# Attention scores of steps 4 and 5 issued together, in a two-layer hybrid encoder

## What was changed

The scores of step 5 are issued right behind those of step 4, between units 12 and 13, into banks 4 and 5; before, they were issued behind unit 13 into banks 2 and 3. The wait of step 5's scores on step 4's exponentials goes. The values of the first sequence now wait until the exponentials of step 5 are done (six steps instead of four). The places of `AM` and `AX` in the order stay.

```diff
-AS_PAIR = 2
+AS_PAIRS = (2, 4)
...
-        if i == AS_PAIR:
+        if i in AS_PAIRS:
             steps += [("AS", i), ("AS", i + 1)]
-        elif 0 <= i < 8 and i != AS_PAIR + 1:
+        elif 0 <= i < 8 and i - 1 not in AS_PAIRS:
             steps += [("AS", i)]
...
         def score_bank(i):
-            return 4 if i == AS_PAIR + 1 else 2
+            return 4 if i - 1 in AS_PAIRS else 2
...
                 pe.wait_ge(pt_done, L * 8 + 4 * b + 4)
-                pe.wait_ge(as_exp, L * 8 + 4)
+                pe.wait_ge(as_exp, L * 8 + AS_PAIRS[-1] + 2)
...
-                if i and i != AS_PAIR + 1:
+                if i and i - 1 not in AS_PAIRS:
                     pe.wait_ge(as_exp, L * 8 + i)
```

## The program it belongs to

```python
def one_block(args):
    i, q_blk = args
    ...
    sc = jnp.einsum("bqhgd,bkhd->bhgqk", q_blk, k_blk).astype(jnp.float32) * scale
    ...
    sc = jnp.where(mask, sc, MASK_VALUE)
    m = jnp.maximum(jnp.max(sc, axis=-1, keepdims=True), sink_b)
    p = jnp.exp(sc - m)
    denom = jnp.sum(p, axis=-1, keepdims=True) + jnp.exp(sink_b - m)
    probs = (p / denom).astype(v_blk.dtype)
    return jnp.einsum("bhgqk,bkhd->bqhgd", probs, v_blk)
```

## The kernel as it stood

| what | number |
|---|---|
| median of three runs | 1280.62 us (1280.45 to 1280.63) |
| profiled execution, its span | 1280.71 us, 1278.9 us |
| TensorE busy, share of the span | 1270.2 us, 99% |
| TensorE, share of the chain that ended last | 96% |
| VectorE, ScalarE, GpSimd busy | 62%, 49%, 11% |
| granted TensorE clock, mean | 0.999 |
| start of one projection matmul to the next (101.11 to 101.34 us) | 0.23 us |
| start of the first sequence's values (line 969), second layer | 737.48 us |

### Profiler output for the unedited kernel

One profiled execution on the slowest core, in us unless ns is written; L12 is line 12 of the kernel. 1 busy time (PEld: TensorE's weight loads), 2 busy tenths in 40 slices (PEclk: granted clock), 3 DMA queues, 4 the chain that ended last, 5 costly groups with the idle time before them and its releaser, 6 DMA issues.

```text
span 1278.9 us, 17033 instructions
## 1 busy us (share of the span) xinstructions
PE 1270.2 (99%) x6956; PEld 1054.0 (82%) x6956; DVE 791.2 (62%) x1063; ACT 622.4 (49%) x943; POOL 140.0 (11%) x137
## 2 busy tenths in 40 slices
PE   9999999999999999999999999999999999999997
PEld 8878778888888888888888787788988888888886
DVE  7998898865444444343379988978664444443425
ACT  6888766445333333311287877653543333332112
POOL 2055410000000000000021652100100000000000
PEclk9999999999999999999999999999999999999999
DMA  5476766323333233433145757663133333334232
GB/s 203 153 172 130 156 128 193 119 83 100 99 99 98 92 94 97 132 99 99 54 133 161 174 116 165 119 204 105 54 126 93 95 97 99 99 99 132 94 96 106
DMA packets 44157, 152.35 MB, mean 119 GB/s; under 512 B 4944, under 2 KB 9456, under 8 KB 42928
## 3 DMA queue, kind: packets, MB, share of 16 engines
q1 hardware_dynamic: 38160, 130.01, 31.9%
q0 software_dynamic: 5920, 21.26, 10.1%
HBM read 142.86 MB, written 6.29 MB: 117 GB/s over the span
## 4 chain that ended last, share of the span: by engine, by line
PE 96%; DVE 2%; DMA 0%; ACT 0%; POOL 0%; issue 0%; SPq 0%; DVEq 0%
PE ps L933 18%; PE ps L935 18%; PE ps L934 18%; PE ps L1143 10%; PE ps L1145 10%; PE ps L1144 10%; PE ps L1013 4%; PE ps L1363 2%; PE ps L1135 1%; PE ps L969 1%; PE ps L1022 1%; PE ps L987 1%; DVE cv L1587 1%; PE ps L1310 1%; PE ps L1347 1%; PE ps L1336 1%
## 5 line engine op out<-in xcount | busy, mean ns | idle before, releaser
L933 PE MATMUL ps<-hhi,whi 128*128 128x512 f32 x1040 | 409.8, 394 | 0.2
L934 PE MATMUL ps<-hlo,whi 128*128 128x512 f32 x1040 | 405.0, 389 | 0.0
L935 PE MATMUL ps<-hhi,wlo 128*128 128x512 f32 x1040 | 405.0, 389 | 0.0
L674 ACT ACTIVATE whi<-raw 128x1024 fp32r<-128x1024 f32 x208 | 219.6, 1057 | 216.8 <-DMA raw<-in_units 216.7
L1423 DVE TENSOR_TENSOR wlo<-raw,whi 128x1024 fp32r<-128x1024 f32 x168 | 205.5, 1225 | 146.5 <-ACT whi L674 146.5
L933 PEld LDWEIGHTS ps<-hhi,whi 128*128 128x128 f32 x1040 | 195.2, 188 | 45.8 <-issue 4.6
L935 PEld LDWEIGHTS ps<-hhi,wlo 128*128 128x128 f32 x1040 | 195.2, 188 | 41.4
L934 PEld LDWEIGHTS ps<-hlo,whi 128*128 128x128 f32 x1040 | 195.3, 188 | 39.4
L1143 PE MATMUL ps<-whi,uhi 128*128 128x512 f32 x352 | 137.0, 389 | 0.0
L1144 PE MATMUL ps<-whi,ulo 128*128 128x512 f32 x352 | 136.9, 389 | 0.0
L1145 PE MATMUL ps<-wlo,uhi 128*128 128x512 f32 x352 | 136.9, 389 | 0.0
(11 more groups left out here) (198 smaller groups left out, 1561.7 us busy)
## 6 DMA issues: line engine op xcount, KB each, us to landing
raw<-in_units SPq DMA_DIRECT2D x208, 512.0 KB, 3.6
wlo<-in_units POOLq DMA_DIRECT2D x40, 512.0 KB, 5.6
gb<-in_gb SPq DMA_DIRECT2D x5, 1024.0 KB, 5.5
h_kept<-hb SPq DMA_DIRECT2D x2, 2048.0 KB, 8.9
ha<-h_kept SPq DMA_DIRECT2D x2, 2048.0 KB, 9.5
hb<-in_x SPq DMA_DIRECT2D x4, 512.0 KB, 5.8
v_rep<-v_tm SPq DMA_DIRECT2D x32, 64.0 KB, 3.3
out_y<-hb SPq DMA_DIRECT2D x8, 256.0 KB, 2.0
```

The lines of the kernel that those rows point to most:

```text
L674: A(whi[:, m % RING, :], raw[:, m % RING, :], ACT.Copy).then_inc(unit_hi, 1)
L933: mm(out, whi[:, slot, cols], xhi, start=start, stop=False)
L934: mm(out, whi[:, slot, cols], xlo, start=False, stop=False)
L935: return mm(out, wlo[:, slot, cols], xhi, start=False, stop=stop)
```

## Measured

Change in run time: +0.15%.

| kernel | median of 20 runs | ratio to the kernel before, 95% interval |
|---|---|---|
| before | 1280.60 us (1280.39 to 1280.72) | |
| with the change | 1282.42 us (1282.28 to 1282.69) | 1.0015 [1.0009, 1.0021] |

The change costs 1.82 us, 0.14% of the time. The span of the profiled execution went from 1278.9 to 1280.6 us. The page after, part 1, shows the same work as before: TensorE's busy time differs by 0.2 us (1270.2 before), so the loss is idle time.

A forecast was written before the change was run, and what follows sets the result against it. The prediction took TensorE to bound the kernel where the change acts. It added the values' later starts in the two layers, 1280.6 + 0.86 + 0.87, to 1282.4 us, range 1281.3 to 1283.4.

The forecast's parts named there:

- TensorE bounds this stretch: Where the change acts, TensorE has 96% of the chain that ended last, so any new wait in its queue counts.
- VectorE's transposes and the copies of the values wait on TensorE already and move with it: Behind the delayed values, both should move with TensorE, and nothing downstream gives the time back.
- Making the scores earlier does not make the exponentials earlier: VectorE's queue holds step 5's mask until 103.16; the last exponential ends at 107.55 in the first layer, 738.25 in the second.
- The values start 0.1 us behind the last exponential of step 5: First batch's values start near 107.65 with an estimated 0.1 us hand-off, 0.86 us later; second layer 0.87 us later.
- the hand-off: From step 5's last exponential on ScalarE to the values on TensorE, estimated at 0.1 us.
- The sum, 1282.4 us: Whole kernel: 1280.6 + 0.86 + 0.87 = 1282.4 us, the added delays of the values in the two layers.
- Breaking into the projection stream once fewer saves 0.28 us in each layer: Step 5's scores leave the place behind unit 13 for a pair: 1.22 - 0.71 - 0.23 = 0.28 us saved per layer.
- The slower case, 1283.4 us: Shifted unit 13 delays ScalarE's chain before step 5's exponentials, and so the values, by 0.5 us per layer; slower: chance 0.13.

## Afterwards

### Why the prediction was right

The main cause: the values of the first sequence wait for the exponentials of step 5, whose scores the change puts into banks that the values write. Counted from the start of step 4's scores, the values start 0.97 us later than before in the first layer and 0.92 us in the second; they are next in TensorE's order, so it stands idle until then. Keeping the move but laying step 5's scores into the other pair of banks gave 1280.31 us; keeping the old order and adding only the wait gave 1282.62 us; the change took 1282.42 us and the kernel before 1280.60 us (1280.70 beside the two runs).

The start of step 4's scores to the start of the values, read from TensorE's timeline of each kernel, shows the same in both layers:

| kernel | first layer | second layer | both, against before |
|---|---|---|---|
| before | 106.79 - 93.35 = 13.44 us | 737.48 - 724.04 = 13.44 us | |
| with the change | 107.67 - 93.26 = 14.41 us | 739.20 - 724.84 = 14.36 us | +1.89 us |
| the move without the wait | 106.78 - 93.53 = 13.25 us | 737.29 - 724.02 = 13.27 us | -0.36 us |
| the wait without the move | 107.80 - 93.41 = 14.39 us | 739.40 - 725.00 = 14.40 us | +1.91 us |

The last column accounts for the measured +1.82, -0.39 and +1.92 us (the -0.39 is within the interval of its ratio, 0.9988 to 1.0006). The rows that the table rests on and that do not stand above, by kernel in its order:

```profile
93.35 0.38 PE L987 MATMUL ps<-k_hi,ahi 64*128 64x256 f32 x2
724.04 0.39 PE L987 MATMUL ps<-k_hi,ahi 64*128 64x256 f32 x2
737.48 3.15 PE L969 MATMUL ps<-p_t,v_rep 32*64 32x256 f32 x128
```

```profile
724.84 0.38 PE L987 MATMUL ps<-k_hi,ahi 64*128 64x256 f32 x2
```

```profile
724.02 0.39 PE L987 MATMUL ps<-k_hi,ahi 64*128 64x256 f32 x2
737.29 3.15 PE L969 MATMUL ps<-p_t,v_rep 32*64 32x256 f32 x128
```

```profile
725.00 0.38 PE L987 MATMUL ps<-k_hi,ahi 64*128 64x256 f32 x2
739.40 3.14 PE L969 MATMUL ps<-p_t,v_rep 32*64 32x256 f32 x128 [0.89 <-issue]
```

The steps of the prediction, one by one:

- *TensorE bounds this stretch, so a new wait there is paid in full.* This held. Between the values of the first layer and step 4's scores of the second, the distance is 617.25 us before (106.79 to 724.04) and 617.17 us after (107.67 to 724.84). From the values of the second layer to the end of the span it is 541.4 us in both. So nothing further down gave the time back or added to it.
- *VectorE's transposes and the copies of the values wait on TensorE already and move with it.* This held for the transposes, which begin 3.26 us behind the start of the values before and 3.25 us after (110.05 and 110.92, first layer). It did not hold for ScalarE's copies. Before, ScalarE was busy with its own queue and took them up 3.90 us behind the start of the values (110.69 - 106.79); after, 3.17 us (110.84 - 107.67), with a wait of 0.17 us on TensorE. ScalarE thus took up 0.73 us of the delay, and the time did not change, because no wait of TensorE on these copies stands among its waits. The copies before and after:

```profile
110.69 1.19 ACT L877 ACTIVATE ahi<-ps 128x256 fp32r<-128x256 f32 x4
```

```profile
110.84 1.21 ACT L877 ACTIVATE ahi<-ps 128x256 fp32r<-128x256 f32 x4 [0.17 <-PE ps L969]
```

- *Making the scores earlier does not make the exponentials earlier.* This held. VectorE takes up the mask of step 5 9.81 us behind step 4's scores before and 9.80 us after, though those scores were finished some 7.6 us sooner. Its own queue holds the mask, and the last exponential ends 4.4 us later in both kernels.
- *The values start 0.1 us behind the last exponential of step 5, 0.86 and 0.87 us later than before.* The mechanism was right; the delay measured 0.97 and 0.92 us. The term that was too small is the hand-off from ScalarE to TensorE: the 0.1 us was an estimate that rests on no row, and it measured 0.22 and 0.21 us. In the second layer the exponential also ended 0.06 us sooner behind step 4's scores than before (14.15 us instead of 14.21).
- *The sum, 1282.4 us.* The terms as written, 1280.6 + 0.86 + 0.87, give 1282.33 us. That the forecast meets the measured 1282.42 us to 0.02 us is therefore luck of the rounding; the terms themselves give 1.73 us for a measured 1.82.
- *Breaking into the projection stream once fewer saves 0.28 us in each layer.* With the move kept and the wait taken away this saving is 0.19 and 0.17 us; in the first layer 0.31 us is gained up to the work behind unit 13 and 0.11 us is lost there again, where the transposes' weight load now waits 0.40 us for VectorE. In the change itself the saving pays nothing, and the prediction's total rightly left it out: when the values start is set by ScalarE, not by when TensorE arrives.
- *The slower case, 1283.4 us, in which the shifted unit 13 also pushes ScalarE's chain back by 0.5 us.* It did not happen. The last exponential of step 5 ends 14.20 us behind step 4's scores before (107.55 - 93.35) and 14.19 us after (107.45 - 93.26).

A part of the saving of one entry can be read from rows: the first of the scores' matmuls, which use half of the rows (64*128 where the projection has 128*128), starts 0.32 us behind the last projection matmul (92.94 to 93.26) where projection matmuls follow at 0.23 us. The Trainium skill, "TensorEngine Tiling (Array Packing)", section Key Properties, says that a change of tiling mode drains TensorE; these rows agree, though they show only the longer gap, and a pair makes one such change fewer. That the wait cannot simply be left out follows from the Trainium skill's "PSUM — Partial Sum Buffer", section "PSUM bank collisions raise a hardware error": TensorE and another engine must be kept apart by semaphores on one bank and the same 32 partitions. No run here let the two meet there; the move without the wait gives them other banks instead.

### What to carry to other kernels

When work is moved ahead in one engine's queue, ask which queue sets when its result is used up; if another engine's order holds that, the result only lies longer in its buffer, and whoever needs the buffer next pays. Here the same move with the two buffers exchanged cost nothing (1280.31 us, with the kernel before at 1280.70), because the buffer needed first held the result that is read first. A wait on a bounding engine that the profile gives to issue can still be a semaphore: compare its end with the end of whatever the program waits for, and confirm by a run that adds or removes that one wait.

### What the runs showed of the hardware

- From the end of the last exponential on ScalarE to the first matmul that waits for it, TensorE took 0.22 and 0.21 us with the change and 0.21 us with the wait alone, where the prediction had estimated 0.1 us.
- In front of line 969 the program waits for several semaphores, and a wait of some 1 us for ScalarE's appears in TensorE's rows as issue, not under ScalarE's name, in both kernels that have it (1.06 and 0.89 us, first layer). It is gone in the kernel that keeps the move without the wait (1.45 and 1.27 us from the start of the last projection matmul to the values, against 0.31 us).
